# Gathers of u and v rows issued one by one at blocks reckoned from VectorE's order, and u-stage groups of equal length

## The chip, the cores and the metric

One core of a Trainium2 chip runs the whole kernel. The metric is the device time of one execution in microseconds; three runs of the kernel before lie between 4063.78 and 4068.24 us, with a median of 4065.25 us. Line numbers are those of the kernel before.

## The reference

The kernel computes one layer of a hybrid trunk for 1024 prompt tokens and 32 sample tokens: sparse and forgetting attention, cross-attention, a retrieval feed-forward of 16384 single-neuron experts (PEER), a final norm. Only the last part matters here:

```python
eidx = jnp.take_along_axis(cidx, si, axis=-1)          # 8 heads x 16 experts for each token
g = jax.nn.softmax(sv, axis=-1)
h = jax.nn.gelu(jnp.einsum('td,thkd->thk', xb, u[eidx]).astype(jnp.float32), approximate=False)
return jnp.einsum('thk,thkd->td', (g * h).astype(v.dtype), v[eidx])
```

Each token needs 128 rows of u and 128 rows of v, picked by its own expert numbers.

## The kernel before, in words

The tokens are split in two. For 512 "dense" tokens the kernel multiplies by all of u, in 128 blocks of 128 experts: this is the **u stage**. For the other tokens ("sparse") it fetches single rows: one gather moves 128 rows of 1024 numbers, one row to each partition. Five engines work on the u stage at once, each through its own queue in program order; semaphores join them.

- **SP** loads block n of u (`raw<-in_ut`) and stores the finished block (`s_hid<-flat`).
- **ACT** rounds a block (`round`, L1596), applies gelu to a finished product (`gelu`, L1619) and copies a few other things. `round(n + 2)` stands behind `gelu(n)`, so it runs when product n is done.
- **POOL** takes the rounded part from the block (`split`, L1601). Iteration n of POOL's loop over blocks makes `split(n + 2)` first and then issues gathers: u rows for VectorE (L2498), each of which waits (`dotted`) until the row eleven gathers earlier in the same ring has been used, and v rows (L2586), which have a ring of eight buffers.
- **PE** makes `product(n)` (L1611, 24 matmuls of 512 columns), which waits for `split(n)`. Behind 32 of the products, those of the blocks in `SUM_BLOCKS`, stands a **sum** (L2622, eight 512-column matmuls over a batch of four v rows). Batch b has v rows 4b to 4b + 3. Its sum raises `summed` by one, which frees its four buffers.
- **DVE** (VectorE) makes the dot product of each gathered u row with the token's row (L1950), between the steps of the routing (top-16 searches) of the next token tiles. The routing is written as a list of pieces with a cost for each, and dot products are put between the pieces. The first gathers of the stage are of rows 128 and on, and DVE gets to these dot products behind one step that needs a gelu of ACT's in block 8.

`CHUNKS_AT` cuts the 128 blocks into groups, one for each tile that is still to be routed; in a group's middle PE and ACT make that tile's routing scores, at its end they turn an earlier tile's routes. `show_rows` on ACT puts the next tile's token rows where DVE reads them, and waits for the last dot product of the tile before.

What sets the place of a gather on POOL before the change: u rows are spread evenly over a group, from its fifth block on, and v rows come in batches of four:

```python
while batch < 32 and GELU_BLOCK < n and SUM_BLOCKS[batch] <= n + 6:
    for g in range(4):
        i_row = 4 * batch + g
        if i_row >= N_ROW:
            pool.wait_ge(sums.summed, (i_row - N_ROW) // 4 + 1)
```

So row i waits for the sum of batch (i - 8) // 4, that is, for the batch that had its buffer before.

Of the kernel before, what the change touches and what calls it, by code (L numbers as in the profile page):

```python
# [14 lines left out]
P = 128  # L15
# [5 lines left out]
QT = 9  # L21
# [8 lines left out]
PH, NKEY, PK = 8, 128, 16  # L30
# [1498 lines left out]
ORDER = tuple(range(NS)) + (QT - 1,) + tuple(range(NS, QT - 1))  # L1529
N_EARLY = 3  # L1530
FIRST_IN_U = 4
CHUNKS_AT = (0, 0, 0, 0, 28, 22, 22, 22, 21, 9, 4)
CHUNKS_TO = tuple(sum(CHUNKS_AT[:j]) for j in range(len(CHUNKS_AT) + 1))
DOTS_AT = (0, 0, 128, 64, 64, 64, 64, 64, 0, 0)
DOTS_TO = tuple(sum(DOTS_AT[:j]) for j in range(len(DOTS_AT) + 1))
DOTS_FROM = {2: (11, 8), 3: (9, 8), 5: (6, 10), 7: (6, 10)}
SHOW_AT = {1: (4, 3), 2: (6, 2), 3: (8, 2)}
N_LAST = 96
N_DOT = NSP - N_LAST
N_ROW = 8  # L1540
NCAND = 64
WEIGH_AT, GELU_BLOCK, TURN_BLOCK, SUM_FROM, SUM_TO = (3, 8), 8, 16, 22, 122
SUM_BLOCKS = tuple(SUM_FROM + b * (SUM_TO - SUM_FROM) // 31 for b in range(32))
assert CHUNKS_TO[-1] == NKEY and DOTS_TO[-1] == N_DOT and len(CHUNKS_AT) == QT + 2 == len(DOTS_AT) + 1


class Rows:
# [336 lines left out]
def route(nc, sem, dram, keep, mx, sems):  # L1884


    with ExitStack() as ctx:
# [49 lines left out]
        def chunks(j):  # L1937

            return range(CHUNKS_TO[j], CHUNKS_TO[j + 1])
# [5 lines left out]
        def dot(d):  # L1945
# [5 lines left out]
                                     scale=1.0, scalar=0.0, op0=ALU.mult, op1=ALU.add,  # L1951
                                     accum_out=hn[:, d:d + 1]).then_inc(dotted, 1)

        def dots(goal):

            while n_dot[0] < goal:
                dot(n_dot[0])
                n_dot[0] += 1
                yield 1.3

        def tail(j):
# [177 lines left out]
            yield 2.6  # L2139
            yield from dots(N_DOT)  # L2140

        progress = Progress(work())

        def reach(j, q):

# [108 lines left out]
        @block.vector  # L2254
        def _(engine):
            nonlocal dve
            dve = engine

            def mark():

                marks.append((n_dot[0], n_eid[0]))

            us = 4.4
            for k in range(KD):
                mx.split_src(dve, k)
            dve.wait_ge(h_loaded, 32)
            for n in range(MIX, QRY):
                progress.fill(us)
                if n == MIX + 4:
                    reach(2, S_DONE)  # L2270
                mx.add_out(dve, n)
                mark()
            for k in range(KD):
                mx.split_gained(dve, k)
            norm_q.dve(dve)
            dve.wait_ge(norm_q.normed, norm_q.all)
            for n in range(QRY, ATT):
                progress.fill(us)
                mx.scale_q(dve, n)
                mark()  # L2280
            mx.attend_dve(dve, lambda: progress.fill(2.4))
            attended.append((n_dot[0], n_eid[0]))
            for n in range(ATT, PKQ):
                progress.fill(us)
                mx.add_out(dve, n)
                mark()
            norm_f.dve(dve)
            dve.wait_ge(norm_f.normed, norm_f.all)
            mx.make_x(dve)
            for n in range(PKQ, END):  # L2290
                progress.fill(us + 1.0)
                if n == PKQ + 4:
                    reach(2, TAIL + 1)
                mark()
            first_dots.append(n_dot[0])
            now[0] = RINGS[1]
            progress.until(lambda: False)
            assert n_step[0] == STEPS * QT
# [101 lines left out]
        @block.scalar  # L2400
        def _(act):
            def show_rows(i):

                if i > 0:
                    act.wait_ge(x_loaded, 16 * i)
                    act.wait_ge(dotted, i * P)
                act.activation(row_flat, xrow[:, :], ACT.Copy).then_inc(row_shown, 1)
                if (i + 1) * P < N_DOT:
                    act.wait_ge(row_shown, i + 1)
                    act.dma_start(xrow[:, :], dram["s_x"][i]).then_inc(x_loaded, 16)  # L2410

            def next_high(n):

                if n < END:
                    mx.high_w(act, n)
                else:
                    hidden.round(act, n - END)

            mx.high_w(act, 0)
            for k in range(KD):  # L2420
                mx.round_src(act, k)
            mx.high_w(act, 1)
            show_rows(0)
            for n in range(MIX, QRY):
                next_high(n + 2)
                if n == MIX:
                    keep_routes(act, 0)
                if n < QRY - 1:
                    norm_q.square(act, n, (mx.bank_free, mx.done(n)))
            for k in range(KD):  # L2430
                mx.round_gained(act, k)
            norm_q.square(act, KD - 1, (mx.bank_free, mx.done(KD - 1)))
            norm_q.sqrt(act)
            for n in range(QRY, ATT):
                next_high(n + 2)
            mx.attend_act(act)
            for n in range(ATT, PKQ):
                next_high(n + 2)
                norm_f.square(act, n - ATT, (mx.bank_free, mx.done(n)))
            norm_f.sqrt(act)  # L2440
            for k in range(KD):
                mx.round_x(act, k)
            for n in range(PKQ, END):
                next_high(n + 2)
                mx.keep_pq(act, n)
                if PKQ + 3 <= n < PKQ + 7:
                    copy_part(act, 3, n - PKQ - 3, part_bank)
                if n == PKQ + 8:
                    keep_routes(act, 1)
            for j in range(FIRST_IN_U, QT + 2):  # L2450
                for n in chunks(j):
                    if n == 0:
                        exponents(act, 2)
                    if n == CHUNKS_TO[j + 1] - 1 and j <= QT:
                        exponents(act, j - 1)
                    if n == GELU_BLOCK:
                        act.wait_ge(dotted, P)
                        act.activation(hn[:, 0:P], hn[:, 0:P], ACT.Gelu).then_inc(gelued, 1)
                    if n == TURN_BLOCK + 1:
                        act.wait_ge(weights_turned, 1)  # L2460
                        act.activation(sums.wt, w_ps, ACT.Copy).then_inc(sums.kept, 1)
                    for z in range(8):
                        if n == (TURN_BLOCK + 1 if z < 2 else SUM_BLOCKS[4 * z - 5] + 2):
                            sums.place(act, z)
                    if n == SUM_BLOCKS[-1] + 2:
                        act.wait_ge(sums.summed, 32)
                        act.activation(v_rows[0], sums.ps[:, 0].rearrange("p a b -> p (a b)"), ACT.Copy).then_inc(z_kept, 1)
                        act.wait_ge(z_kept, 1)
                        act.dma_start(dram["s_ysp"], v_rows[0]).then_inc(z_stored, 16)
                    hidden.gelu(act, n)  # L2470
                    if n + 2 < NKEY:
                        hidden.round(act, n + 2)
                    if j < QT and 0 <= n - middle(j) < 4:
                        copy_part(act, j, n - middle(j), part_bank)
                    for i, (at, k) in SHOW_AT.items():
                        if (at, k) == (j, n - CHUNKS_TO[j]):
                            show_rows(i)
                keep_routes(act, j - 2)

        @block.gpsimd  # L2480
        def _(pool):
# [40 lines left out]
            gathers(first_dots[0])  # L2522
            for n in range(2):
                hidden.split(pool, n)
            batch = 0
            for j in range(FIRST_IN_U, QT + 2):
                first = done[0]
                for i, n in enumerate(chunks(j)):
                    if n + 2 < NKEY:
                        hidden.split(pool, n + 2)  # L2530
                    last = max(first, min(DOTS_TO[j] + 7, N_DOT))
                    gathers(min(last, first + -(-(last - first) * max(i - 3, 0) // max(CHUNKS_AT[j] - 4, 1))))
                    if n == GELU_BLOCK:
                        for a in range(2):
                            pool.memset(sums.wz[:, a, :], 0.0).then_inc(sums.cleared, 1)
                        pool.wait_ge(idt_ready, 1)
                    while batch < 32 and GELU_BLOCK < n and SUM_BLOCKS[batch] <= n + 6:
                        for g in range(4):
                            i_row = 4 * batch + g
                            if i_row >= N_ROW:  # L2540
                                pool.wait_ge(sums.summed, (i_row - N_ROW) // 4 + 1)
                            sums.gather(pool, batch, g, v_rows[i_row % N_ROW], v_row_ready[i_row % N_ROW])
                        batch += 1


TB = 128
# [842 lines left out]
```

## Time and profile before

| | us |
|---|---|
| median of three runs | 4065.25 |
| the profiled execution | 4065.69 |
| its span in the trace | 4063.9 |
| of it the u stage, first product's start to last product's end | 964.2 |
| PE / DVE / ACT / POOL busy in the u stage | 841 / 686 / 235 / 740 |

The profiled execution took 1.8 us more than its span, and 0.4 us more than the median of the runs. The u stage is read from the trace by the first and the last of the 3072 matmuls of L1611.

### The profile page before, as it was taken

The numbers are of one execution on the slowest core, as the hardware profiler recorded it, in microseconds if no ns is written. First come the engines' busy times: TensorE is split into PE (matmuls) and PEld (weight loads), VectorE is DVE, ScalarE is ACT, GpSimd is POOL, SyncE is SP. The second block draws the span as 40 slices with busy tenths as digits, with TensorE's granted clock in tenths as the row PEclk, the third lists the DMA queues.
The fourth block names the chain that finished last, engine by engine and source line by source line (L and its number), as shares of the span: only waits on it lengthen the run. The fifth ranks groups of instructions, "written<-read, shape, count | busy, mean of one in ns | idle before, by whom it ended". The sixth has DMA issues, their size and how long they took to land. (4 is left out here: it accounts for less than half of the span.)

```text
span 4063.9 us, 49831 instructions
## 1 busy us (share of the span) xinstructions
PE 3511.4 (86%) x17237; PEld 2543.9 (63%) x17237; DVE 2440.8 (60%) x5657; ACT 1161.2 (29%) x2269; POOL 1947.6 (48%) x1480
## 2 busy tenths in 40 slices
PE   7889887998899888898878888898588877989998
PEld 4445555698788666776656666665456555656554
DVE  3754434747667677776685767687545545665334
ACT  1213332121166422222222222266522112222111
POOL 0000002124200356788778787755275666666773
PEclk9888988998899989999999999999899888999999
DMA  2002103213510377999999999869997788988995
GB/s 114 10 32 59 54 31 131 99 42 115 159 52 17 126 249 268 352 350 359 375 346 401 367 401 366 331 237 406 329 367 286 287 315 320 349 314 302 356 363 208
DMA packets 335835, 980.05 MB, mean 241 GB/s; under 512 B 34448, under 2 KB 84504, under 8 KB 334080
## 3 DMA queue, kind: packets, MB, share of 16 engines
q0 software_dynamic: 156672, 570.49, 36.7%
q1 hardware_dynamic: 173584, 389.78, 27.3%
q10 hardware_dynamic: 5360, 16.91, 1.2%
q8 instruction: 130, 2.13, 0.2%
q14 instruction: 89, 0.73, 0.1%
HBM read 874.66 MB, written 102.41 MB: 240 GB/s over the span
## 5 line engine op out<-in xcount | busy, mean ns | idle before, releaser
L2964 PE MATMUL e_y_ps<-e_wh,e_vh 128*128 128x512 f32 x3072 | 790.4, 415 | 152.1 <-DVE oT L3170 113.0
L1611 PE MATMUL n_ps<-n_xh_flat,n_wh 128*128 128x512 f32 x3072 | 765.6, 409 | 124.5 <-POOL n_wh L1601 122.7
L2964 PEld LDWEIGHTS e_y_ps<-e_wh,e_vh 128*128 128x128 f32 x3072 | 597.9, 198 | 372.5 <-issue 138.0
L1611 PEld LDWEIGHTS n_ps<-n_xh_flat,n_wh 128*128 128x128 f32 x3072 | 600.7, 198 | 292.5 <-POOL n_wh L1601 145.9
L1025 POOL CAST m_wh<-raw 128x1024 fp32r<-128x1024 f32 x40 | 42.2, 1055 | 909.1 <-issue 657.9
L3070 POOL TENSOR_TENSOR e_vh<-raw,e_vh 128x1024 fp32r<-128x1024 f32 x128 | 309.1, 2417 | 163.9 <-ACT e_vh L2992 162.2
L1950 DVE CUSTOM_DVE_ANT_0 oT<-oT,n_row_ps 128x1024 f32<-128x1024 f32 x216 | 260.9, 1229 | 201.0 <-DMA oT<-in_u,eid 198.1
L3117 DVE TENSOR_TENSOR xrow<-xrow,m_ring 128x512 f32<-128x512 f32 x128 | 147.4, 1155 | 363.4 <-DMA xrow<-s_hid 250.6
L1601 POOL TENSOR_TENSOR n_wh<-raw,n_wh 128x1024 fp32r<-128x1024 f32 x128 | 307.8, 2406 | 95.3 <-ACT n_wh L1596 93.5
L1950 DVE CUSTOM_DVE_ANT_0 m_ring<-m_ring,n_row_ps 128x1024 f32<-128x1024 f32 x203 | 243.6, 1217 | 97.7 <-DMA m_ring<-in_u,eid 95.2
L1062 PE MATMUL m_ps<-m_xh_flat,m_wh 128*128 128x272 f32 x1920 | 261.5, 298 | 40.7 <-DVE oT L1095 12.3
L1062 PE MATMUL n_ps<-n_xh_flat,n_wh 128*128 128x512 f32 x960 | 246.2, 415 | 44.0 <-POOL n_wh L1041 22.8
L1062 PEld LDWEIGHTS m_ps<-m_xh_flat,m_wh 128*128 128x128 f32 x1920 | 254.4, 196 | 46.0 <-issue 20.6
L1619 ACT ACTIVATE flat<-n_ps 128x512 f32<-128x512 f32 x128 | 76.6, 598 | 688.6 <-PE n_ps L1611 679.8
L3170 DVE TENSOR_TENSOR oT<-e_y_ps,oT 128x512 f32<-128x512 f32 x256 | 169.3, 686 | 171.1 <-PE e_y_ps L2964 170.5
L2586 POOL DMA_INDIRECT e_rows<-in_v,eid x224 | 226.9, 1013 | 62.9 <-issue 54.4
L1041 POOL TENSOR_TENSOR n_wh<-raw,n_wh 128x1024 fp32r<-128x1024 f32 x40 | 95.7, 2394 | 335.4 <-ACT n_wh L1035 334.9
L1062 PEld LDWEIGHTS n_ps<-n_xh_flat,n_wh 128*128 128x128 f32 x960 | 188.1, 199 | 99.7 <-POOL n_wh L1041 38.5
L2992 ACT ACTIVATE e_vh<-raw 128x1024 fp32r<-128x1024 f32 x128 | 134.8, 1055 | 369.8 <-DMA raw<-in_v 309.1
L2498 POOL DMA_INDIRECT oT<-in_u,eid x216 | 207.2, 959 | 64.7 <-issue 44.3
L2498 POOL DMA_INDIRECT m_ring<-in_u,eid x203 | 203.6, 1003 | 71.8 <-issue 41.6
L2622 PE MATMUL z_ps<-e_rows,flat 128*32 128x512 f32 x1280 | 186.6, 601 | 17.9 <-DMA e_rows<-in_v,idt_last 17.4
(420 smaller groups left out, 5789.2 us busy)
## 6 DMA issues: line engine op xcount, KB each, us to landing
raw<-in_ut SPq DMA_DIRECT2D x128, 512.0 KB, 5.6
raw<-in_v SPq DMA_DIRECT2D x126, 512.0 KB
s_hid<-flat SPq DMA_DIRECT2D x128, 256.0 KB, 6.3
m_ring<-s_gate SPq DMA_DIRECT2D x64, 512.0 KB, 7.1
xrow<-s_hid SPq DMA_DIRECT2D x126, 256.0 KB
s_gate<-g_stage SPq DMA_DIRECT2D x3, 8192.0 KB, 53.0
raw<-in_w_pq SPq DMA_DIRECT2D x32, 512.0 KB, 4.2
raw<-in_w_out SPq DMA_DIRECT2D x16, 512.0 KB, 4.1
```

The costliest lines, as they stand in the source:

```text
L1062: mm = pe.matmul(self.bank(n, g), wh[:, at % 2, hw, k * P:(k + 1) * P], self.xh[:, hx, k, a:a + c], start=(k == 0 and o == 0), stop=(k == ...
L1601: pool.tensor_tensor(self.uh[:, at % 2, LO, :], self.u[:, at % 2], self.uh[:, at % 2, HI, :].bitcast(F32), ALU.subtract).then_inc(self.mx. ...
L1611: mm = pe.matmul(self.ps[:, n % 2, 0:ND], self.uh[:, at % 2, a, k * P:(k + 1) * P], self.xd[:, b, k, :], start=(k == 0 and o == 0), stop=( ...
L1950: dve.tensor_tensor_reduce(out=rows[b], in0=rows[b], in1=row_flat, scale=1.0, scalar=0.0, op0=ALU.mult, op1=ALU.add, accum_out=hn[:, d:d + ...
L2498: pool.indirect_dma_start(out=rows[b], out_offset=None, in_=dram["u"], in_offset=bass.IndirectOffsetOnAxis(ap=eid[:, d:d + 1], axis=0)).th ...
L2586: pool.indirect_dma_start(out=buffer, out_offset=None, in_=self.rows_dram, in_offset=bass.IndirectOffsetOnAxis(ap=at, axis=0)).then_inc(re ...
L2622: mm = pe.matmul(self.ps[g * 32:(g + 1) * 32, t % 2, half, :], self.wz[:, b // 4 % 2, b % 4 * P + g * 32:b % 4 * P + (g + 1) * 32], buffer ...
L2964: mm = pe.matmul(y_ps[:, o, 0:TD], vh[:, n % SLOT, a, m * P:(m + 1) * P], wh[n % SLOT][:, b, g * TD:(g + 1) * TD], start=(c == 0 and e == ...
L2992: act.activation(vh[:, n % SLOT, HI, :], v[:, n % 2, :], ACT.Copy).then_inc(v_rounded, 1)
L3070: pool.tensor_tensor(vh[:, n % SLOT, LO, :], v[:, n % 2, :], vh[:, n % SLOT, HI, :].bitcast(F32), ALU.subtract).then_inc(v_split, 1)
L3117: dve.tensor_tensor(by_batch(hid[:, n % 2, :]), by_batch(hid[:, n % 2, :]), gates(n), ALU.mult).then_inc(weighed, 1)
L3170: dve.tensor_tensor(y[:, m, cols], y_ps[:, o % 4, 0:TD], y[:, m, cols], ALU.add).then_inc(y_added, 1)
```

## The change

Only the order of work in the u stage is changed; the work is the same, instruction for instruction. The groups of blocks get new lengths (23, 23, 23, 23, 23, 10, 3 in place of 28, 22, 22, 22, 21, 9, 4). A running `clock` over the list of DVE's pieces gives for each u row d a block, `block_of(d)`, on a scale on which DVE's list in the u stage is stretched over blocks 0 to 125. POOL issues the gather of row d in the first iteration n with `block_of(d) <= n + 2.5`. The v rows are spread too: row i, no longer batch b, is due at `v_row_block(i)` - 6. `show_rows(i)` follows `block_of` of the last dot product of the tile before.

```diff
-CHUNKS_AT = (0, 0, 0, 0, 28, 22, 22, 22, 21, 9, 4)
+CHUNKS_AT = (0, 0, 0, 0, 23, 23, 23, 23, 23, 10, 3)
+PIECE_SHARE, LEAD = 0.64, 2.5
-SHOW_AT = {1: (4, 3), 2: (6, 2), 3: (8, 2)}
+def v_row_block(i):
+    return SUM_FROM + (i - 3) * (SUM_TO - SUM_FROM) // (4 * 31)
...
+        def block_of(d):
+            return (dot_clock[d] - u_began[0]) / (clock[0] - u_began[0]) * (NKEY - 3)
...
+                    for i in range(1, -(-N_DOT // P)):
+                        if n == max(int(block_of(i * P - 1)) + 2, 1):
+                            show_rows(i)
...
-            batch = 0
-            for j in range(FIRST_IN_U, QT + 2):
-                first = done[0]
-                for i, n in enumerate(chunks(j)):
-                    if n + 2 < NKEY:
-                        hidden.split(pool, n + 2)
-                    last = max(first, min(DOTS_TO[j] + 7, N_DOT))
-                    gathers(min(last, first + -(-(last - first) * max(i - 3, 0) // max(CHUNKS_AT[j] - 4, 1))))
...
-                    while batch < 32 and GELU_BLOCK < n and SUM_BLOCKS[batch] <= n + 6:
-                        for g in range(4):
-                            i_row = 4 * batch + g
-                            if i_row >= N_ROW:
-                                pool.wait_ge(sums.summed, (i_row - N_ROW) // 4 + 1)
-                            sums.gather(pool, batch, g, v_rows[i_row % N_ROW], v_row_ready[i_row % N_ROW])
-                        batch += 1
+            v_row = 0
+            for n in range(NKEY):
+                if n + 2 < NKEY:
+                    hidden.split(pool, n + 2)
...
+                gathers(sum(block_of(d) <= n + LEAD for d in range(N_DOT)))
+                while v_row < P and GELU_BLOCK < n and v_row_block(v_row) <= n + 6:
+                    if v_row >= N_ROW:
+                        pool.wait_ge(sums.summed, (v_row - N_ROW) // 4 + 1)
+                    sums.gather(pool, v_row // 4, v_row % 4, v_rows[v_row % N_ROW], v_row_ready[v_row % N_ROW])
+                    v_row += 1
+            gathers(N_DOT)
```

The first place is POOL's queue from iteration 19 on. `n_wh` is a split, `in_u` a u gather, `in_v` a v gather; before, the splits below are those of blocks 22, 23, 24 and 25:

```order
L2498 DMA m_ring<-in_u,eid 128x1024 x3
L2586 DMA m_mk_p<-in_v,r_idt 128x1024 x2
L2586 DMA m_mv_p<-in_v,r_idt 128x1024 x2
L1601 TENSOR_TENSOR n_wh<-raw,n_wh 128x1024
L2498 DMA oT<-in_u,eid 128x1024 x3
L1601 TENSOR_TENSOR n_wh<-raw,n_wh 128x1024
L2498 DMA oT<-in_u,eid 128x1024 x3
L1601 TENSOR_TENSOR n_wh<-raw,n_wh 128x1024
L2498 DMA r_more<-in_u,eid 128x1024
L2498 DMA m_ring<-in_u,eid 128x1024 x2
L2586 DMA n_q_flat<-in_v,r_idt 128x1024 x4
L1601 TENSOR_TENSOR n_wh<-raw,n_wh 128x1024
```

After the change, from the gathers of iteration 19 on, with the splits of blocks 22, 23 and 24:

```order
L2518 DMA m_ring<-in_u,eid 128x1024 x2
L2518 DMA oT<-in_u,eid 128x1024 x2
L2602 DMA m_mv_p<-in_v,r_idt 128x1024
L1606 TENSOR_TENSOR n_wh<-raw,n_wh 128x1024
L2518 DMA oT<-in_u,eid 128x1024 x3
L2602 DMA n_q_flat<-in_v,r_idt 128x1024 x2
L1606 TENSOR_TENSOR n_wh<-raw,n_wh 128x1024
L2602 DMA n_q_flat<-in_v,r_idt 128x1024
L1606 TENSOR_TENSOR n_wh<-raw,n_wh 128x1024
L2518 DMA oT<-in_u,eid 128x1024
L2518 DMA r_more<-in_u,eid 128x1024
L2602 DMA n_q_flat<-in_v,r_idt 128x1024
```

The v rows that came four at a time behind the splits of blocks 21 and 24 (rows 4 to 7, then 8 to 11) now stand singly or in pairs: row 7 ahead of the split of block 22, rows 8 and 9 behind that split, row 10 behind the split of block 23, row 11 behind that of block 24.

The second place is PE's queue at the first sum. Before, the run of 120 matmuls is products 18 to 22; the eight matmuls into `n_a_ps` from `n_q_flat` are the sum of batch 0, which uses the buffers that rows 8 to 11 need:

```order
L1611 MATMUL n_ps<-n_xh_flat,n_wh 128x512 x120
L2622 MATMUL n_a_ps<-n_q_flat 32x512 x8
L1611 MATMUL n_ps<-n_xh_flat,n_wh 128x512 x72
L2622 MATMUL n_a_ps<-m_mk_p,n_q_flat 32x512 x2
L2622 MATMUL n_a_ps<-m_mv_p,n_q_flat 32x512 x2
```

After the change, where the run of 144 matmuls is products 17 to 22:

```order
L1616 MATMUL n_ps<-n_xh_flat,n_wh 128x512 x144
L2638 MATMUL n_a_ps<-n_q_flat 32x512 x8
L2369 MATMUL n_a_ps<-con,r_num 128x128 x3
L1616 MATMUL n_ps<-n_xh_flat,n_wh 128x512 x72
L2638 MATMUL n_a_ps<-m_mk_p,n_q_flat 32x512 x2
L2638 MATMUL n_a_ps<-m_mv_p,n_q_flat 32x512 x2
```

The first sum stands behind product 22 as it did before; only the turn of routes (`r_num`), which stood some blocks later, now follows it.

The third place is the head of POOL's queue in the stage. Before, seven splits (blocks 0 to 6) and then:

```order
L1601 TENSOR_TENSOR n_wh<-raw,n_wh 128x1024 x7
L2498 DMA m_ring<-in_u,eid 128x1024 x3
L1601 TENSOR_TENSOR n_wh<-raw,n_wh 128x1024
L2498 DMA m_ring<-in_u,eid 128x1024
L2498 DMA oT<-in_u,eid 128x1024 x2
L1601 TENSOR_TENSOR n_wh<-raw,n_wh 128x1024
L2498 DMA oT<-in_u,eid 128x1024 x3
```

Now six splits (blocks 0 to 5) and then:

```order
L1606 TENSOR_TENSOR n_wh<-raw,n_wh 128x1024 x6
L2518 DMA m_ring<-in_u,eid 128x1024
L1606 TENSOR_TENSOR n_wh<-raw,n_wh 128x1024
L2518 DMA m_ring<-in_u,eid 128x1024 x3
L2518 DMA oT<-in_u,eid 128x1024 x2
L1606 TENSOR_TENSOR n_wh<-raw,n_wh 128x1024
L2518 DMA oT<-in_u,eid 128x1024 x3
L1606 TENSOR_TENSOR n_wh<-raw,n_wh 128x1024
L2518 DMA oT<-in_u,eid 128x1024
```

The first u gathers come one iteration earlier, and thirteen instead of nine stand ahead of the split of block 9 (the last two of these thirteen are in the row behind those shown).

## Rows read from the trace of the kernel before

**Rows 1.** The page: busy time of each engine over the span.
```profile
span 4063.9 us, 49831 instructions
...
PE 3511.4 (86%) x17237; PEld 2543.9 (63%) x17237; DVE 2440.8 (60%) x5657; ACT 1161.2 (29%) x2269; POOL 1947.6 (48%) x1480
```

**Rows 2.** Windows: the u stage, its dense part, one product, its quiet end.
```profile
core 0: us, PE busy (x) PEld busy (x) DVE busy (x) ACT busy (x) POOL busy (x), PEclk, DMA share, GB/s
1709.67:2673.84 964.17, 841.12 (x3766) 635.33 (x3767) 685.52 (x1988) 234.54 (x320) 740.36 (x577) 0.94 0.93 355
1754.00:2603.00 849.00, 726.35 (x3250) 544.40 (x3250) 583.13 (x1542) 199.72 (x276) 685.73 (x549) 0.93 0.98 377
2568.30:2575.40 7.10, 7.10 (x28) 5.50 (x32) 0.27 (x3) 0.02 (x1) 6.20 (x5) 0.80 1.03 413
2604.00:2652.00 48.00, 47.64 (x225) 36.33 (x225) 45.72 (x217) 12.67 (x17) 21.73 (x12) 1.00 0.56 197
```

**Rows 3.** Waits in the u stage: us in total, times, longest us.
```profile
DVE oT L1950 <- DMA oT<-in_u,eid: 177.2, 76, 21.2
...
PE n_ps L1611 <- POOL n_wh L1601: 122.7, 42, 12.7
POOL n_wh L1601 <- ACT n_wh L1596: 93.5, 29, 7.2
...
POOL oT L2498 <- DVE gh L1950: 7.3, 26, 0.3
...
POOL m_mv_p L2586 <- PE n_a_ps L2622: 0.6, 2, 0.3
```

**Rows 4.** POOL in order of time, one iteration with eight gathers.
```profile
2577.83 2.43 POOL L1601 TENSOR_TENSOR n_wh<-raw,n_wh 128x1024 fp32r<-128x1024 f32 x1
2580.42 0.95 POOL L2498 DMA_INDIRECT m_ring<-in_u,eid  x1 [0.16 <-issue]
2581.68 0.94 POOL L2498 DMA_INDIRECT m_ring<-in_u,eid  x1 [0.30 <-issue]
...
2589.14 0.94 POOL L2586 DMA_INDIRECT n_q_flat<-in_v,r_idt  x1 [0.30 <-issue]
2590.11 2.38 POOL L1601 TENSOR_TENSOR n_wh<-raw,n_wh 128x1024 fp32r<-128x1024 f32 x1
```

**Rows 5.** PE in order of time, products and sums of the same part.
```profile
2534.03 5.72 PE L1611 MATMUL n_ps<-n_xh_flat,n_wh 128*128 128x512 f32 x24
2543.96 7.28 PE L1611 MATMUL n_ps<-n_xh_flat,n_wh 128*128 128x512 f32 x24 [4.21 <-POOL n_wh L1601]
...
2568.24 7.05 PE L1611 MATMUL n_ps<-n_xh_flat,n_wh 128*128 128x512 f32 x24 [4.00 <-POOL n_wh L1601]
2575.22 1.92 PE L2622 MATMUL n_a_ps<-n_q_flat 128*32 128x512 f32 x16
...
2592.53 8.46 PE L1611 MATMUL n_ps<-n_xh_flat,n_wh 128*128 128x512 f32 x24 [3.91 <-POOL n_wh L1601]
```

**Rows 6.** POOL in an iteration without a gather.
```profile
2111.54 2.40 POOL L1601 TENSOR_TENSOR n_wh<-raw,n_wh 128x1024 fp32r<-128x1024 f32 x1 [3.04 <-ACT n_wh L1596]
```

**Rows 7.** ACT around block 8, in order of time.
```profile
1748.41 0.60 ACT L1619 ACTIVATE flat<-n_ps 128x512 f32<-128x512 f32 x1 [3.90 <-PE n_ps L1611]
...
1753.85 0.60 ACT L1619 ACTIVATE flat<-n_ps 128x512 f32<-128x512 f32 x1 [3.90 <-PE n_ps L1611]
...
1755.29 0.30 ACT L2458 ACTIVATE gh<-gh 128x128 f32<-128x128 f32 x1
```

**Rows 8.** DVE after it, up to its first dot product of the stage.
```profile
1755.62 0.29 DVE L2006 TENSOR_TENSOR gh<-gh 128x128 f32<-128x128 f32 x1 [5.69 <-ACT gh L2458]
...
1760.55 1.21 DVE L1950 CUSTOM_DVE_ANT_0 m_ring<-m_ring,n_row_ps 128x1024 f32<-128x1024 f32 x1
```

**Rows 9.** Groups by line: gathers into eight other buffers in the later v stage.
```profile
L2586 POOL DMA_INDIRECT oT<-in_v,eid x96 | 104.3, 1087 | 79.4 <-PE z_ps L2622 56.9 <-issue 22.4
```

More of the change, by code:

```diff
@@ L1952, in dot @@
                                      accum_out=hn[:, d:d + 1]).then_inc(dotted, 1)
+        clock, dot_clock, u_began = [0.0], [], []
+        def block_of(d):
+            return (dot_clock[d] - u_began[0]) / (clock[0] - u_began[0]) * (NKEY - 3)
         def dots(goal):
             while n_dot[0] < goal:
+                dot_clock.append(clock[0])
                 dot(n_dot[0])
                 n_dot[0] += 1
+                clock[0] += 1.3 * (1 - PIECE_SHARE)
                 yield 1.3
@@ L2140, in work, with timed @@
             yield from dots(N_DOT)
-        progress = Progress(work())
+        def timed():
+            for cost in work():
+                clock[0] += cost * PIECE_SHARE
+                yield cost
+        progress = Progress(timed())
         def reach(j, q):
@@ L2295, in _ @@
             first_dots.append(n_dot[0])
+            u_began.append(clock[0])
             now[0] = RINGS[1]
@@ L2474, in _ @@
                         copy_part(act, j, n - middle(j), part_bank)
-                    for i, (at, k) in SHOW_AT.items():
-                        if (at, k) == (j, n - CHUNKS_TO[j]):
-                            show_rows(i)
                 keep_routes(act, j - 2)
@@ L2524, in _ @@
                 hidden.split(pool, n)
-            batch = 0
-            for j in range(FIRST_IN_U, QT + 2):
-                first = done[0]
-                for i, n in enumerate(chunks(j)):
-                    if n + 2 < NKEY:
-                        hidden.split(pool, n + 2)
-                    last = max(first, min(DOTS_TO[j] + 7, N_DOT))
-                    gathers(min(last, first + -(-(last - first) * max(i - 3, 0) // max(CHUNKS_AT[j] - 4, 1))))
[L2533 to L2536, printed above, removed]
-                    while batch < 32 and GELU_BLOCK < n and SUM_BLOCKS[batch] <= n + 6:
-                        for g in range(4):
-                            i_row = 4 * batch + g
-                            if i_row >= N_ROW:
-                                pool.wait_ge(sums.summed, (i_row - N_ROW) // 4 + 1)
-                            sums.gather(pool, batch, g, v_rows[i_row % N_ROW], v_row_ready[i_row % N_ROW])
-                        batch += 1
+            v_row = 0
+            for n in range(NKEY):
+                if n + 2 < NKEY:
+                    hidden.split(pool, n + 2)
+                if n == GELU_BLOCK:
+                    for a in range(2):
+                        pool.memset(sums.wz[:, a, :], 0.0).then_inc(sums.cleared, 1)
+                    pool.wait_ge(idt_ready, 1)
+                gathers(sum(block_of(d) <= n + LEAD for d in range(N_DOT)))
[5 more added lines that the diff above has]
+            gathers(N_DOT)
 TB = 128
```

## The prediction

> **What bounds the kernel now.** I read the page first, for the shares, then the windows of the u stage, then its waits, and last the timelines of POOL and PE. PE is the busiest engine over the span and POOL has only 48% [rows 1], which says little: the change touches one stage. There the windows show 964.2 us, with POOL at 740 us and PE at 841 us busy, and transfers at 93% [rows 2]. No engine is full, so the waits decide. PE waits 122.7 us for POOL's splits, POOL 93.5 us for ACT's rounding, DVE 177 us for one of the rings of gathered rows, and POOL never more than 0.3 us for a dot product or a sum [rows 3]. DVE is thus fed, not waited for, and the queue that PE waits for is POOL's.
>
> POOL's own timeline shows what its time is. A split takes 2.4 us, a gather 0.94 us and 0.30 us of issue until the next, 1.245 us in all [rows 4]. An iteration with eight gathers lasts 12.3 us from split to split. PE needs 5.44 us for a product (the distance of two gelus [rows 7]) and 1.92 us more for a sum [rows 5], so it stands idle behind such an iteration: 3.9 to 4.2 us, and the product after it takes 7.05 to 8.46 us where an undisturbed one takes 5.72 [rows 5]. In one of those the granted clock is 0.80, in the quiet end 1.00 [rows 2]: part of it runs at 1.2 GHz.
>
> So the stage is one chain on POOL: 128 splits, 448 gathers (320 of u, 128 of v), and POOL's waits. POOL's work with its issue steps is about 865 us (964 less the 93.5 us and some 6 us behind the last split). **The change leaves this work as it is; it can only change what POOL waits for.**
>
> **The change, part by part.** I counted, in the order of instructions, the gathers of each iteration and the blocks whose sum each v row waits for.
>
> (a) *Evening out.* Before, 25 iterations have no gather, 17 have eight and 10 seven. After, 11 have none, 15 have one, 6 two, 8 three, and the other 85 four to six. An iteration without a gather leaves POOL waiting 3.04 us for ACT [rows 6], up to 7.2 us where a sum lies between [rows 3]; one with a single gather some 1.8 us (3.04 less 1.245). The present 93.5 us is 25 times 3.1 us and some sums. After: 11 times 3.2 and about 10 times 1.8 (the other single gathers stand in iterations that wait for a sum, below) make 53 us, with sums some 60 us. Gain 33 us, bounds 25 and 40. That is all that smoothing can give: a lighter peak saves PE's idle time, but not POOL's.
>
> (b) *The wait of v rows for sums.* Row i waits for the sum of batch (i - 8) // 4. Before, rows 8 on stand where that sum is of block n or n - 1 in iteration n; as `split(n + 2)` has itself waited for product n, the sum is over by then, and the trace shows 0.6 us of wait in all [rows 3]. After, the rows of a batch are spread over three blocks **ahead** of the old place, while the sums stay. Of the 30 batches that reuse a buffer, the first row of 29 now stands in iteration n where the sum is that of block n + 2 (the other: n + 1). Rows 8 and 9, in iteration 20, need the sum behind product 22. When POOL comes there, it has just ended `split(22)`, the split that product 22 waits for. So it must see the whole of product 22 and its sum: 5.6 + 1.9 = 7.5 us from the end of the split [rows 5]. The u gathers ahead in the iteration use some of this: over the 30 iterations 85 gathers stand ahead, mostly three (11) or four (8). Behind the waiting gather stand the remaining u gathers and `split(23)`, so PE too has nothing to do until then. Sum: 29 x 7.5 - 85 x 1.245 = 217.5 - 105.8 = **112 us** of new waits on POOL. The lower bound, half of it, holds if PE were mostly well ahead; nothing in the rows says so, since PE waits for splits. That POOL does stop for such sums is seen in the later v stage, with the same helper and eight buffers: 56.9 us [rows 9].
>
> (c) *Late products.* The 7.5 us hold at the full clock and with PE ready at the split's end. After a sum POOL still issues a gather or two and a split, 3.6 to 4.9 us, in which PE is idle: as long as the idle times behind which products now take 1.3 to 2.7 us more [rows 5]. Each of the 29 may bring such a product. Only where it, or a product with its sum, still runs at the next such split is POOL's wait longer. I take 28 us, 15 of 29 times 1.9; bounds 0 and 29 x 1.9 = 55.
>
> (d) *The head.* Thirteen u gathers now stand ahead of `split(9)`, nine before. The twelfth reuses the buffer of row 128, whose dot product begins at 1760.55 and takes 1.21 [rows 8], because DVE stands before it at a gelu of ACT's in block 8 [rows 7, 8]. Product 7 ended by 1753.85, so the buffer is free 7.9 us after. `split(8)` ends some 1.3 us before product 7 does, two gathers later POOL asks for that buffer, 1.1 us after the product; it waits some 7 us, of which a few are regained in gathers already issued. I take +5, bounds 0 and 8. Later DVE follows easily: its 686 us are 71% of the present stage [rows 2] and would be 64% of one of 1076 us.
>
> (e) *At nothing:* `show_rows` on ACT now waits at blocks 47 and 93 for dot products that come about then; one copy either way, and at most the time of a few dot products each, if DVE is late: 0 to 8 us each. The new group lengths move scores and turns by up to six blocks; DVE has finished the steps that they need well before, and SP's five loads of scores move with them.
>
> Sum: +112 + 28 - 33 + 5 = +112 us on the profiled 4065.7, that is 4177.7; the median lies 0.4 us lower, so **4177 us**.
>
> **Rivals.**
>
> *Covered sums, faster.* If POOL came to the v rows after the sums, only (a) and (d) would be left: 4065.7 - 33 + 5 = 4038. It decides at six gathers ahead in the iteration (6 x 1.245 = 7.5 us), or at PE running 1.4 blocks ahead. For it: iterations are fuller than before. Against: never more than five stand ahead, and PE waits for POOL 42 times now [rows 3]. Chance 0.05.
>
> *Transfers set the pace, no change.* In the dense part the transfer engines are at 0.98, 377 GB/s [rows 2]; bytes stay. If they set the pace, POOL's new waits would only take the place of waits behind full queues: about 4066. Against: gathers cost POOL 0.94 us whether transfers are busy or not [rows 4], and 413 GB/s were reached for 7 us [rows 2], by which the dense part would need 775 us, not 849. Chance 0.04. The Trainium skill, Perfetto Trace Analysis, Roofline, bounds one active core by its 16 DMA engines at some 435 GB/s. By that rule, too, the dense part has room: an estimate from it gives 736 us.
>
> *All late, slower still.* Every one of the 29 products behind a wait is slow, and it always lies on POOL's way; ACT stops in `show_rows` twice. (c) 55 in place of 28, (e) 16, (d) 8: 4177 + 27 + 16 + 3 = 4223. Chance 0.15. The Trainium skill, TensorE: Matmul & The Clock Gate, HAM oscillation, says that a loop that makes TensorE wait in every round pays for the cold clock in every round; the rows with 7.05 to 8.46 us agree, and what it would make of this is the 55.
>
> *Half the waits.* PE is ahead at half the sums, (b) 56: 4121. Chance 0.08.
>
> **How the numbers follow.** The forecast has 0.68. Its own range is 4137 to 4215: the bounds of (a), (c) and (d) taken together give +72 (0 and 0 for (c) and (d), 40 for (a)) and +150 (55, 8 and 25). To hold 8 in 10 it takes in the nearer parts of the last two rivals: 4128 to 4225. 0.2%, 8 us, is about what this measurement can tell from no change. Faster by more has the first rival, 0.05; within it lies the second, 0.04; the rest, 0.91, is slower.
>
> **What the changed profile would show.** Of (b): POOL's v gathers waiting for PE's sums, about 30 times, 110 to 150 us in total, where now it is 0.6; behind each, PE waiting for a split. Of (a): POOL's wait for ACT down from 93.5 to about 60 us. Of (c): a lower mean granted clock in the stage than 0.94. Of (d): one wait of POOL of about 7 us for a dot product near block 8. POOL's busy time stays at about 740 us, and everything outside the u stage as it is. I am wrong if POOL hardly waits for sums, or if DVE's dot products turn out late and POOL's waits for them grow beyond the head.

## The result: 110 us slower, as POOL stops for the sums

The changed kernel takes 4174.12 us (median of four runs, 4170.47 to 4175.66); the kernel before took 4064.52 us over its four runs, one more than was known ahead. The ratio is 1.0267, with a 95% interval of 1.025 to 1.0285. The forecast was 4177 us, with a range of 4128 to 4225.

In the changed kernel's rows the split has the line L1606, the product L1616, a u gather L2518, a v gather L2602 and the sum L2638.

The page of the changed kernel, whose profiled execution took 4170.47 us, shows the busy time of each engine over the span. These lines answer to [rows 1]:

```profile
span 4168.7 us, 49831 instructions
...
PE 3546.6 (85%) x17237; PEld 2564.8 (62%) x17237; DVE 2447.8 (59%) x5657; ACT 1161.4 (28%) x2269; POOL 1938.6 (47%) x1480
```

The instructions are as many as before on every engine; PE is busy for 35 us longer, all of it in the products, of which 41 take over 7 us where 22 did before. The windows of the u stage, from the first product's start to the last one's end, and of 5.8 us of one product in it (columns as in [rows 2]):

```profile
core 0: us, PE busy (x) PEld busy (x) DVE busy (x) ACT busy (x) POOL busy (x), PEclk, DMA share, GB/s
1706.61:2783.14 1076.53, 880.09 (x3766) 658.26 (x3767) 685.13 (x1988) 235.05 (x320) 736.19 (x577) 0.92 0.87 318
1866.80:1872.60 5.80, 5.78 (x14) 4.58 (x15) 1.94 (x4) 0.00 (x0) 2.84 (x3) 0.52 0.96 317
```

The stage has grown by 112.3 us, from 964.2 to 1076.5, and POOL is busy in it no longer than before (736 against 740 us). The rest of the span is 7.5 us shorter. Nothing was touched there, and over the ten kernels of this study its two parts vary by as much: the stage begins between 1703.6 and 1711.5 us, and the part behind it lasts 1383 to 1395 us.

The waits of the stage say what POOL does with the time. They answer to [rows 3] (us in total, times, longest us):

```profile
PE n_ps L1616 <- POOL n_wh L1606: 196.3, 81, 5.8
...
POOL m_mk_p L2602 <- PE n_a_ps L2638: 77.5, 15, 8.6
POOL n_q_flat L2602 <- PE n_a_ps L2638: 75.1, 15, 7.9
POOL n_wh L1606 <- ACT n_wh L1601: 65.2, 20, 6.8
```

POOL's v gathers (L2602) now wait 30 times for PE's sums (L2638), 152.6 us in all, where before it was 0.6 us. Its waits for ACT's rounding have fallen from 93.5 to 65.2 us. PE's waits for POOL's splits have become twice as many.

The first of these waits shows how they come about. POOL in order of time (start, us, instruction, idle time before it and what ended that), at the split of block 22 and the gathers of iteration 20:

```profile
1864.40 2.36 POOL L1606 TENSOR_TENSOR n_wh<-raw,n_wh 128x1024 fp32r<-128x1024 f32 x1
1866.93 0.95 POOL L2518 DMA_INDIRECT oT<-in_u,eid  x1 [0.16 <-issue]
1868.18 0.94 POOL L2518 DMA_INDIRECT oT<-in_u,eid  x1 [0.30 <-issue]
1869.43 0.95 POOL L2518 DMA_INDIRECT oT<-in_u,eid  x1 [0.30 <-issue]
1877.32 0.94 POOL L2602 DMA_INDIRECT n_q_flat<-in_v,r_idt  x1 [6.94 <-PE n_a_ps L2638]
1878.56 0.94 POOL L2602 DMA_INDIRECT n_q_flat<-in_v,r_idt  x1 [0.30 <-issue]
1879.52 2.35 POOL L1606 TENSOR_TENSOR n_wh<-raw,n_wh 128x1024 fp32r<-128x1024 f32 x1
```

PE in order of time over the same stretch:

```profile
1866.82 8.34 PE L1616 MATMUL n_ps<-n_xh_flat,n_wh 128*128 128x512 f32 x24 [3.54 <-POOL n_wh L1606]
1875.09 1.92 PE L2638 MATMUL n_a_ps<-n_q_flat 128*32 128x512 f32 x16
1876.94 0.55 PE L2369 MATMUL n_a_ps<-con,r_num 128*128 128x128 f32 x3
1881.92 11.43 PE L1616 MATMUL n_ps<-n_xh_flat,n_wh 128*128 128x512 f32 x42 [4.42 <-POOL n_wh L1606]
```

Product 22 starts 0.06 us after its split ends at 1866.76. POOL issues three u gathers, reaches row 8, and stands until product 22 and the sum behind it are over. Only then come the two gathers and the split of block 23, for which PE has waited 4.42 us when it begins product 23 (the 42 matmuls of the last row are this and the start of the next; each of the sum's eight matmuls is listed as two). This product 22 itself took 8.34 us, since the granted clock in 5.8 us of it was 0.52, that is, mostly the lower level (1.2 GHz); PE had stood idle 3.54 us before it. PE is thus late because POOL was late, and POOL because it stood behind PE.

### The profile page after: what moved, and what is told of

Same layout as the page of the kernel before. It is cut to its first block and busy times, and to the rows that moved or that the text cites. A ratio compares the mean times of both kernels' runs of the same rounds, so it can differ in the third digit from the quotient of the medians.

```text
span 4168.7 us, 49831 instructions
## 1 busy us (share of the span) xinstructions
PE 3546.6 (85%) x17237; PEld 2564.8 (62%) x17237; DVE 2447.8 (59%) x5657; ACT 1161.4 (28%) x2269; POOL 1938.6 (47%) x1480
## 5 line engine op out<-in xcount | busy, mean ns | idle before, releaser
L1616 PE MATMUL n_ps<-n_xh_flat,n_wh 128*128 128x512 f32 x3072 | 801.1, 422 | 198.2 <-POOL n_wh L1606 196.3
L1616 PEld LDWEIGHTS n_ps<-n_xh_flat,n_wh 128*128 128x128 f32 x3072 | 623.1, 206 | 380.9 <-POOL n_wh L1606 241.1
L1606 POOL TENSOR_TENSOR n_wh<-raw,n_wh 128x1024 fp32r<-128x1024 f32 x128 | 308.3, 2409 | 67.2 <-ACT n_wh L1601 65.2
L1062 PE MATMUL n_ps<-n_xh_flat,n_wh 128*128 128x512 f32 x960 | 245.9, 415 | 42.6 <-POOL n_wh L1041 21.7
L2602 POOL DMA_INDIRECT e_rows<-in_v,eid x224 | 224.7, 1003 | 63.9 <-issue 54.8
L1062 PEld LDWEIGHTS n_ps<-n_xh_flat,n_wh 128*128 128x128 f32 x960 | 188.1, 199 | 97.9 <-POOL n_wh L1041 36.9
L2518 POOL DMA_INDIRECT oT<-in_u,eid x216 | 207.4, 960 | 64.0 <-issue 40.2
L2518 POOL DMA_INDIRECT m_ring<-in_u,eid x203 | 197.3, 972 | 74.6 <-issue 38.4
L2638 PE MATMUL z_ps<-e_rows,flat 128*32 128x512 f32 x1280 | 186.2, 600 | 15.9 <-DMA e_rows<-in_v,idt_last 15.7
```

Source lines behind the costliest of these rows:

```text
L1062: mm = pe.matmul(self.bank(n, g), wh[:, at % 2, hw, k * P:(k + 1) * P], self.xh[:, hx, k, a:a + c], start=(k == 0 and o == 0), stop=(k == ...
L1606: pool.tensor_tensor(self.uh[:, at % 2, LO, :], self.u[:, at % 2], self.uh[:, at % 2, HI, :].bitcast(F32), ALU.subtract).then_inc(self.mx. ...
L1616: mm = pe.matmul(self.ps[:, n % 2, 0:ND], self.uh[:, at % 2, a, k * P:(k + 1) * P], self.xd[:, b, k, :], start=(k == 0 and o == 0), stop=( ...
L2518: pool.indirect_dma_start(out=rows[b], out_offset=None, in_=dram["u"], in_offset=bass.IndirectOffsetOnAxis(ap=eid[:, d:d + 1], axis=0)).th ...
L2602: pool.indirect_dma_start(out=buffer, out_offset=None, in_=self.rows_dram, in_offset=bass.IndirectOffsetOnAxis(ap=at, axis=0)).then_inc(re ...
L2638: mm = pe.matmul(self.ps[g * 32:(g + 1) * 32, t % 2, half, :], self.wz[:, b // 4 % 2, b % 4 * P + g * 32:b % 4 * P + (g + 1) * 32], buffer ...
```

## Experiments

**The v rows alone, without the new order of u rows.** The kernel before, with nothing but the loop over single v rows:

```diff
-                    while batch < 32 and GELU_BLOCK < n and SUM_BLOCKS[batch] <= n + 6:
-                        for g in range(4):
...
+                    while v_row < P and GELU_BLOCK < n and v_row_block(v_row) <= n + 6:
+                        if v_row >= N_ROW:
+                            pool.wait_ge(sums.summed, (v_row - N_ROW) // 4 + 1)
+                        sums.gather(pool, v_row // 4, v_row % 4, v_rows[v_row % N_ROW], v_row_ready[v_row % N_ROW])
+                        v_row += 1
```

> The kernel before, with only its v rows issued one by one as in the changed kernel; u gathers, rows shown and group lengths as before. Theory A: 29 waits of POOL for sums, 140 to 155 us, POOL's wait for ACT some 65 us: 4160 to 4180, as slow as the whole change. Theory B: within 10 us of the kernel before.

It took 4173.91 us, 1.0276 of before (1.0261 to 1.0291): all of the loss. Its waits of POOL in the stage (here L2589 is the v gather and L2625 the sum):

```profile
POOL m_mk_p L2589 <- PE n_a_ps L2625: 79.3, 15, 8.9
POOL n_wh L1606 <- ACT n_wh L1601: 69.8, 21, 7.6
POOL n_q_flat L2589 <- PE n_a_ps L2625: 69.5, 14, 8.9
```

So 148.8 us of waits for sums, as in the whole change, and most of the gain at ACT's rounding too. The loss needs neither the new order of the u rows nor the new lengths of the groups.

**The rest alone: u rows and groups as changed, v rows in their old batches.**

```diff
-                while v_row < P and GELU_BLOCK < n and v_row_block(v_row) <= n + 6:
+                while v_row < P and GELU_BLOCK < n and SUM_BLOCKS[v_row // 4] <= n + 6:
```

> The changed kernel, but the four v rows of a batch are again issued together, as before the change; the u gathers and the group lengths stay as changed. Theory A (v rows stand ahead of the sums that free their buffers, and POOL's queue with the splits stops for them): POOL's waits for sums fall from 152.6 us to under 2 us, POOL's wait for ACT to some 80 us (23 iterations without a gather in place of 25 before), time 4050 to 4065, at or a little under the kernel before. Theory B (the u gathers, placed by a reckoned block, and the new group lengths make the loss: POOL, ACT or DVE wait for one another there): about 4170, and the waits for sums, if gone, come back as waits for dot products or scores.

4056.70 us, 0.9986 (0.9975 to 0.9997). POOL waits 0.3 us for sums, and for ACT hardly less than the 93.5 us of before, where 80 were expected:

```profile
POOL n_wh L1606 <- ACT n_wh L1601: 90.0, 32, 6.8
```

The reordered u rows alone even out little: 23 iterations have no gather, against 25 before and 11 in the changed kernel. The single v rows are what fills them.

**The sums earlier, POOL's queue untouched.** In the changed kernel, PE's loop puts the sum of a block ahead of the block's product instead of behind it:

```diff
-                    hidden.product(pe, n)
...
                     for b in range(32):
                         if SUM_BLOCKS[b] == n:
...
+                    hidden.product(pe, n)
```

> The changed kernel with POOL's queue untouched, v rows where the change puts them. Only on PE a sum now stands ahead of the product of its block and no longer behind it. Theory A (POOL stops for the product that stands ahead of the sum): at the split's end the sum is the next thing on PE, so a wait is at most 1.9 us of a sum and some 0.5 us of signals, less the gathers ahead: in all under 20 us where the changed kernel has 152.6; time 4035 to 4060. If it is the spread of the v rows itself that costs (more iterations with four to six gathers, transfers without a pause), the time stays near 4174.

4045.37 us, 0.9952 (0.9937 to 0.9967). This is the run that settles the cause: POOL issues the same instructions in the same order, and the loss is gone. POOL's waits for sums, from its waits in the stage:

```profile
POOL m_mk_p L2602 <- PE n_a_ps L2638: 8.3, 4, 6.1
...
POOL n_q_flat L2602 <- PE n_a_ps L2638: 3.9, 2, 3.1
```

And PE in order of time at the same sum, with products 20 and 21 (48 matmuls) ahead of it and product 22 behind:

```profile
1855.54 13.88 PE L1616 MATMUL n_ps<-n_xh_flat,n_wh 128*128 128x512 f32 x48 [4.78 <-POOL n_wh L1606]
1869.35 1.92 PE L2638 MATMUL n_a_ps<-n_q_flat 128*32 128x512 f32 x16
1873.38 5.75 PE L1616 MATMUL n_ps<-n_xh_flat,n_wh 128*128 128x512 f32 x24 [2.10 <-POOL n_wh L1606]
```

The sum lies in time in which PE would have waited for the split of block 22 anyway. POOL gets to row 8 at 1877.23 with no wait for the sum.

**The v gathers later, PE untouched.** The changed kernel with each v row one block later (`n + 5`), and with two (`n + 4`):

```diff
-                while v_row < P and GELU_BLOCK < n and v_row_block(v_row) <= n + 6:
+                while v_row < P and GELU_BLOCK < n and v_row_block(v_row) <= n + 5:
```

> The changed kernel with a v row due one block later (n + 5). In 29 iterations the first row of a batch now needs the sum of block n + 1, which PE has mostly begun by then. Theory A: the loss is a threshold and not in proportion: each wait shrinks from about 5 us to at most the 1.9 us of a sum, less the gathers ahead, in all under 20 us; 4035 to 4055. A theory of plain distance (each block earlier costs the same) would put it half way, near 4110. Theory B: near 4170.

> The changed kernel with one number changed: a v row is due two blocks later (n + 4 in place of n + 6), so that every row stands where its sum is of block n or earlier. Theory A: no waits for sums (under 5 us), POOL's wait for ACT stays at some 65 us where the kernel before has 93.5, so the time falls below the kernel before by about 28 us less a few at the head: 4030 to 4048. Theory B: the time stays near 4170. If rows now came too late for PE's sums, PE would wait for their transfers and the time would lie above 4065.

One block: 4039.65 us, 0.9942 (0.9929 to 0.9955). Two: 4037.82 us, 0.9951 (0.9937 to 0.9965). With one block the waits of POOL are:

```profile
POOL n_wh L1606 <- ACT n_wh L1601: 64.3, 22, 6.7
...
POOL m_mk_p L2602 <- PE n_a_ps L2638: 4.8, 2, 3.8
...
POOL n_q_flat L2602 <- PE n_a_ps L2638: 2.9, 2, 2.6
```

With two, none for sums and 72.1 us for ACT. The intervals overlap, so which of the two versions is faster stays open. With one block, two single waits, of 2.6 and 3.8 us, are longer than the 1.9 us expected at most, but all four together stay under the 20 us expected. One block takes nearly all of it away: the loss has a threshold. In iteration n the sum behind product n + 2 is one that POOL must see from beginning to end; the sum behind product n + 1 has had a whole iteration of POOL's. Both versions beat the changed kernel, and the kernel before by half a per cent.

**The v rows alone, one block later**, in the kernel of the first experiment:

```diff
-                    while v_row < P and GELU_BLOCK < n and v_row_block(v_row) <= n + 6:
+                    while v_row < P and GELU_BLOCK < n and v_row_block(v_row) <= n + 5:
```

> The kernel before with only its v rows issued one by one, and due at n + 5: u gathers, rows shown and group lengths as before. If evening out the v rows is what gains (POOL waits less for ACT), most of the gain of the changed kernel with n + 5 stands here too: POOL's wait for ACT 65 to 72 us, 4040 to 4055. If the placing of u gathers by VectorE's order gains, the time is that of the kernel before, 4058 to 4066.

4053.48 us, 0.9974 (0.9963 to 0.9986), with 17.4 us of waits for sums and 69.6 for ACT. The time and the wait for ACT lie where they were expected, but this is less than half of the gain of the changed kernel with `n + 5`, not most of it. The new u rows and group lengths, added to this, bring another 14 us (4039.65), though alone they brought 6. By the waits in the table below, 9.7 us of that come from the sums and 5.3 from ACT. The six waits for sums that are left here all lie in the first four iterations of a group, where the old order places no u gather: nothing stands ahead of the v row there that would use up the time until its sum is over.

**The old lengths of the groups,** in the version with `n + 5`:

```diff
-CHUNKS_AT = (0, 0, 0, 0, 23, 23, 23, 23, 23, 10, 3)
+CHUNKS_AT = (0, 0, 0, 0, 28, 22, 22, 22, 21, 9, 4)
```

> The changed kernel with v rows due at n + 5, and with the group lengths of the kernel before. Groups set only where scores, turns and exponents stand on PE and ACT, and no engine waited for those: within 6 us of the same kernel with equal groups (4039.7), POOL's waits unchanged. If equal groups are needed for the gain, 4050 or more, with ACT or DVE waiting for scores.

4044.85 us, 0.9952 (0.9937 to 0.9967), against 0.9942 with the new lengths. This is within the 6 us that were expected, and the intervals overlap: the time tells nothing of the lengths. In the one trace of each, POOL's wait for ACT is not unchanged, as was expected, but 7.6 us longer with the old lengths (71.9 against 64.3).

**Sums spread wider,** in the version with `n + 5`, to fill more of the quiet iterations:

```diff
-..., SUM_FROM, SUM_TO = (3, 8), 8, 16, 22, 122
+..., SUM_FROM, SUM_TO = (3, 8), 8, 16, 19, 125
```

> The changed kernel with v rows due at n + 5, and with the sums spread over blocks 19 to 125 in place of 22 to 122: fewer v rows to an iteration, and some in the eleven iterations at the end that now have no gather. POOL's wait for ACT falls by up to 12 us (some ten gathers at 1.245 us in iterations that were idle): 4025 to 4038. If the last sums then keep the stage from ending (the v rows of the last batch or their copy come last), it is no faster than 4040.

4041.92 us, 0.9943 (0.9924 to 0.9962): no faster, where 4025 to 4038 was expected. The waits for ACT fell as they should, to 55.7 us, but those for sums rose to 18.3 us (7.7 with the narrower spread), so that together they are what they were. There are four waits for sums either way; why they are longer here was not tried.

All runs against the profiled execution of before, from the stage's length and POOL's waits in it (us):

| | wait for ACT | wait for sums | both | stage |
|---|---|---|---|---|
| before | 93.5 | 0.6 | | 964.2 |
| changed | -28.3 | +152.0 | +123.7 | +112.3 |
| v alone | -23.7 | +148.2 | +124.5 | +105.9 |
| u alone, v in batches | -3.5 | -0.3 | -3.8 | -5.1 |
| sum ahead of product | -25.4 | +11.6 | -13.8 | -16.5 |
| v one later | -29.2 | +7.1 | -22.1 | -23.2 |
| v two later | -21.4 | -0.6 | -22.0 | -22.8 |
| v alone, one later | -23.9 | +16.8 | -7.1 | -9.8 |
| one later, old groups | -21.6 | +7.3 | -14.3 | -15.1 |
| one later, sums wider | -37.8 | +17.7 | -20.1 | -20.0 |

In the seven runs without the loss the stage moves with the two waits within 3 us. In the two with it, some 9 us are only named otherwise: a waiting gather has no issue step of its own (0.30 us, thirty times) before it. The gathers were also shorter in all, by 4.7 us in the changed kernel and 7.3 with v alone. With these, 123.7 becomes 110 and 124.5 becomes 108.5.

## Why the prediction was right

The sign, the mechanism and the size held. The step that carries it, that **the change can only change what POOL waits for**, is what the table shows. By the terms:

- **(b), the wait for sums**, and **(c), late products**, were 112 and 28, together 140 us; measured were 152.6 us of waits, 143.6 without the renamed issue steps. Within the sum each was mis-sized. The 7.5 us from the end of the split to the gather are 7.95 where product and PE are undisturbed, as here, one iteration in which product 25 was ready at its split (split's end at 1894.73):

```profile
1892.33 2.40 POOL L1606 TENSOR_TENSOR n_wh<-raw,n_wh 128x1024 fp32r<-128x1024 f32 x1
1894.89 0.95 POOL L2518 DMA_INDIRECT m_ring<-in_u,eid  x1 [0.16 <-issue]
1896.15 0.94 POOL L2518 DMA_INDIRECT m_ring<-in_u,eid  x1 [0.30 <-issue]
1902.68 0.94 POOL L2602 DMA_INDIRECT m_mk_p<-in_v,r_idt  x1 [5.60 <-PE n_a_ps L2638]
1903.64 2.37 POOL L1606 TENSOR_TENSOR n_wh<-raw,n_wh 128x1024 fp32r<-128x1024 f32 x1
```

  Of the 0.45 us more per wait, which the prediction left out, 0.30 lie between the end of the sum's last matmul, at 1902.38, and the gather; over 30 waits the 0.45 us are some 13 us. (c) was too high by about as much: 7 of the 30 products with a sum, not 15, were slow, and they lengthened the waits by 14 us. In five more PE came to the product 0.6 to 3.75 us after the split, 7.1 us in all, which the prediction had no term for. That the total came so near is partly that these errors cancel.
- **(a), evening out**, gave 28.3 us where 33 were said, inside its bounds. The experiments add what the prediction did not tell apart: v rows alone give 23.7, u rows and groups alone 3.5.
- **(d), the head**, gave one wait, of 2.9 us, not of 7, so +2.6 for +5. Two of its steps failed. DVE's first dot product was to begin as late behind product 7 as in [rows 8]; it began 2.8 us less behind it, at 1756.88, because a step of DVE that took 3.06 us in the kernel before took 0.28 (the last section). And POOL asked for the buffer 2.5 us after product 7, not 1.1: the split of block 8 was to end 1.3 us before product 7, but ended 0.1 us after it, at 1753.12 (ACT's gelu of product 7 begins at 1753.00). The wait itself, among POOL's rows in order of time:

```profile
1750.73 2.39 POOL L1606 TENSOR_TENSOR n_wh<-raw,n_wh 128x1024 fp32r<-128x1024 f32 x1
...
1754.54 0.94 POOL L2518 DMA_INDIRECT r_more<-in_u,eid  x1 [0.30 <-issue]
1758.38 0.94 POOL L2518 DMA_INDIRECT m_ring<-in_u,eid  x1 [2.90 <-DVE gh L1955]
```

- **(e), at nothing**, held: ACT waited once, 2.6 us, in `show_rows`, off POOL's way.

Of the rivals, *Covered sums* and *Half the waits* fall with the 30 waits. *Transfers set the pace* falls with the runs: with sums first or v rows later, the stage moves the same bytes up to 23 us faster than before. ([rows 4] shows a gather's 0.94 us beside busy transfers alone; at the stage's head, from 1740 to 1746, with the transfer engines at 0.66, it is 0.94 us too.) *All late* was half right. Behind the 32 sums, 28 products took 7.08 to 8.62 us, in the kernel before 3, with v rows one block later none (an undisturbed one takes 5.7). After 29 of these sums PE comes to the next product only 3.7 to 5.8 us later, 2.6 to 5.8 us of it idle, and the mean granted clock of the stage is 0.92 where it was 0.94. The Trainium skill, TensorE: Matmul & The Clock Gate, HAM oscillation, describes a loop that pays the price of the slow clock in every round, and the trace agrees (28 of 29). But it is paid on PE, and POOL was the chain: by the next sum POOL had issued iterations in which it waits for nobody, and only 7 slow products were still in its way. The price of a slow product counts only where the engine that sets the pace waits for that product.

## What to carry to other kernels

A gather that reuses a buffer waits for that buffer's reader, and everything behind it in the same queue waits too; so ask, for each such wait, whether an earlier wait of that queue has already seen the reader's predecessor done. Here one block of distance decided between 152.6 and 7.7 us of waits: spreading requests evenly was worth 0.5 to 0.6% only once they were placed after that point, or the reader (the sum) was moved ahead of the long product. Read such a wait as a distance from the waiting engine's own last hand-over (from the split's end to the gather, 7.95 us) less what stands in between, and slow products only where that engine meets them.

## What was not expected of the hardware

POOL and DVE wait for each other. In the kernel before, the DVE step `r_dd` at the head took 3.06 us, from 1756.83 to 1759.89, and ended 0.15 us after a split that ran from 1757.35 to 1759.74 (first DVE, then POOL):

```profile
1756.83 3.06 DVE L2091 TENSOR_TENSOR r_dd<-r_sv 128x128 f32<-128x128 f32 x1
```

```profile
1757.35 2.39 POOL L1601 TENSOR_TENSOR n_wh<-raw,n_wh 128x1024 fp32r<-128x1024 f32 x1
```

In the changed kernel no split ran beside it; DVE in order of time:

```profile
1755.95 0.28 DVE L2104 TENSOR_TENSOR r_dd<-r_sv 128x128 f32<-128x128 f32 x1
...
1756.88 1.21 DVE L1955 CUSTOM_DVE_ANT_0 m_ring<-m_ring,n_row_ps 128x1024 f32<-128x1024 f32 x1
```

That is where term (d) lost most of its size, 2.8 of 4.2 us; the later request has the rest. A longer step of DVE on two tiles, in the changed kernel, beside the split of 1879.52 to 1881.87 shown above:

```profile
1879.81 4.21 DVE L2124 TENSOR_TENSOR oT<-con,r_sab 128x2048 f32<-128x2048 f32 x1
1884.06 2.29 DVE L2129 TENSOR_TENSOR oT<-oT,r_fi 128x2048 f32<-128x2048 f32 x1
```

POOL's next rows there:

```profile
1882.02 2.83 POOL L2602 DMA_INDIRECT n_q_flat<-in_v,r_idt  x1 [0.16 <-issue]
1884.87 3.74 POOL L1606 TENSOR_TENSOR n_wh<-raw,n_wh 128x1024 fp32r<-128x1024 f32 x1
```

The same step in the version with v rows one block later (first DVE, then POOL):

```profile
1882.19 2.81 DVE L2124 TENSOR_TENSOR oT<-con,r_sab 128x2048 f32<-128x2048 f32 x1
```

```profile
1880.44 2.41 POOL L1606 TENSOR_TENSOR n_wh<-raw,n_wh 128x1024 fp32r<-128x1024 f32 x1
1883.01 2.83 POOL L2518 DMA_INDIRECT oT<-in_u,eid  x1 [0.16 <-issue]
```

Both times DVE's step ends 2.15 us after the split does (1884.02 behind 1881.87, 1885.00 behind 1882.85), however long it is shown. Both times the gather, 2.83 us in place of 0.94, ends 0.83 or 0.84 us after DVE's step. The split of 1884.87, 3.74 us in place of 2.4, ends 2.26 us after DVE's second step. Each thus begins in earnest when the other is done.

The u stages of the ten traces bear this out. `r_dd` takes 0.27 to 0.29 us in the 38 cases without a split beside it; in 21 of the 22 cases with one it ends 0.15 to 0.16 us after the split, and is shown as 0.36 to 3.07 us long (in the last one the split ends 0.03 us after the step's start). The two wide steps (L2124 and L2129 above) take 2.27 to 2.36 us in 69 cases, and in 21 others end 2.14 to 2.16 us after a split. A split that has to wait for a wide step ends 2.20 to 2.27 us after it in all 11 cases, a gather 0.81 to 0.83 us after it in all 61. Which of the two goes first is not always the one that is shown to start first: in five cases, that of 1756.83 among them, DVE's step starts 0.4 to 0.5 us ahead of the split that it ends behind. Why, these rows do not show.

The Trainium skill, SBUF — State Buffer, Who interferes with whom, says that a DVE instruction with two SBUF inputs and a POOL instruction that reads SBUF contend for a pair of ports that one holds for its whole length; the splits agree. The same section infers that a `tensor_tensor` does not hold up the making of descriptors on POOL; these gathers, 2.83 us in place of 0.94 beside one, do not agree. That it is a port for which the two wait, no run here shows.
